# Three token blocks of 384, 352 and 352, sample-state products in array halves, and a four-bank output projection

## The edit

The token blocks become 384, 352 and 352. The products that read the sample states write 32 output rows for four sequences in each of two column groups of the array, in turn, in place of 64 rows for eight sequences. The sample tokens' x and B are copied twice (`pair_rows`, on GpSimd), so that the transposes give them on partitions 0 to 63 and again on 64 to 127, and the two state updates take their rows from one half each. The small masks (`bmask`, `bsel`, `triS`, `blkS`) and the sample tokens' dt are built for 128 rows. In the second SSD projection the third block's tiles 1, 2 and 3 go to the banks `A[1]`, `A[2]` and `A[3]`, without a wait for `G[2]`.

```diff
-TH = ((0, 368), (368, 736), (736, T))
+TH = ((0, 384), (384, 736), (736, T))
...
+        def ybank(m, c):
+
+            w = TH[c][1] - TH[c][0]
+            return (A[m] if c == 2 and 0 < m < 4 else G[c])[:, 0:w]
...
+            def pair_rows(g):
+
+                pool.wait_ge(conv_done, g * 6 + 6)
+                alone(pool)
+                pool.tensor_copy(xbt[:, 0:XT, :].rearrange("p m (s n) -> p m s n", s=2),
+                                 xs[:, :, SEQ:T].unsqueeze(2).to_broadcast([P, XT, 2, NS]))
+                pool.tensor_copy(xbt[:, XT, :].rearrange("p (s n) -> p s n", s=2),
+                                 bc[:, 0, SEQ:T].unsqueeze(1).to_broadcast([P, 2, NS])).then_inc(xe_done, 1)
...
                     if k == 9:
+                        pair_rows(g)
                         for c in range(3):
                             spread_xe(g, c)
...
-                        dve.tensor_tensor(bm[:, :, :], bcb[0:NS, 0:P].unsqueeze(1).to_broadcast([NS, DB, P]),
-                                          bmask[:, :].unsqueeze(2).to_broadcast([NS, DB, P]), ALU.mult).then_inc(cmbm, 1)
+                        dve.tensor_tensor(bm[:, :, :], bcb[:, 0:P].unsqueeze(1).to_broadcast([P, DB // 2, P]),
+                                          bsel[:, :].unsqueeze(2).to_broadcast([P, DB // 2, P]), ALU.mult).then_inc(cmbm, 1)
...
-                    dve.tensor_tensor(sprod[k % 3][:, 0:w], gap(c), cols(rs, c), ALU.mult).then_inc(g_free[c], 1)
+                    dve.tensor_tensor(sprod[k % 3][:, 0:w], ybank(m, c), cols(rs, c), ALU.mult).then_inc(g_free[c], 1)
...
                     for m in range(XT):
-                        pe.transpose(A[0][0:n, m * P:(m + 1) * P], xs[:, m, o:o + n], ident[:, :])
-                    pe.transpose(A[1][0:n, 0:P], bc[:, 0, o:o + n], ident[:, :])
+                        pe.transpose(A[0][:, m * P:(m + 1) * P], xs[:, m, o:o + n] if c < NT else xbt[:, m, :], ident[:, :])
+                    pe.transpose(A[1][:, 0:P], bc[:, 0, o:o + n] if c < NT else xbt[:, XT, :], ident[:, :])
...
-                    for b in range(DB):
-                        pe.matmul(A[3][0:NS, hp * P:(hp + 1) * P], cm[:, b * NS:(b + 1) * NS], s0t[:, b, :],
-                                  start=b == 0, stop=b == DB - 1)
+                    for b in range(4):
+                        for i in range(2):
+                            pe.matmul(A[3][32 * i:32 * i + 32, hp * P:(hp + 1) * P], cm[:, 160 * i + 32 * b:160 * i + 32 * b + 32],
+                                      s0t[:, 4 * i + b, :], start=b == 0, stop=b == 3)
                     for i in range(2):
-                        mm = pe.matmul(A[1 + 3 * i][:, :], xe[0:NS, hp * P:(hp + 1) * P],
-                                       bm[:, 4 * i:4 * i + 4, :].rearrange("p b n -> p (b n)"), start=True, stop=True)
+                        rows = slice(NS * i, NS * i + NS)
+                        mm = pe.matmul(A[1 + 3 * i][:, :], xe[rows, hp * P:(hp + 1) * P],
+                                       bm[rows, :, :].rearrange("p b n -> p (b n)"), start=True, stop=True)
...
-                    tile(10 + GT + m // 2, yH, yL, XT, use(12 + GT + m), only=c, w=2 * P, m0=m % 2 * P)
+                    tile(10 + GT + m // 2, yH, yL, XT, use(12 + GT + m), only=c, w=2 * P, m0=m % 2 * P,
+                         dst=ybank(m, c) if c == 2 and 0 < m < 4 else None)
```

More of the change, by code:

```diff
@@ L143, in trunk @@
         smaskS = at("smaskS", [NS, NS])
-        bmask = at("bmask", [NS, DB])
+        bmask = at("bmask", [P, 2 * DB])
+        bsel = at("bsel", [P, DB // 2])
         nrm = at("nrm", [P, 48])
@@ L185, in trunk @@
         biasc = small[0:SH, 0:1]
-        (dtT, tokd, ccd, triS, blkS), o = region(T0, "dt", [("dtT", [SH, T], F32), ("tok", [P, SG, NT + 1, 4, HG], F32), ("cc", [P, CT, 29], F32),
+        (dtT, tokd, ccd, triS, blkS), o = region(T0, "dt", [("dtT", [SH, T + NS], F32), ("tok", [P, SG, NT + 1, 4, HG], F32), ("cc", [P, CT, 29], F32),
                                                        ("triS", [P, P], F32), ("blkS", [P, P], F32)])
@@ L221, in trunk @@
         sprod = gpart
-        cm = at("cm", [P, DB * 72], off=T0 + 4096)
-        bm = at("bm", [NS, DB, P], off=scan0 + 2 * 4096)
+        cm = at("cm", [P, DB * 40], off=T0 + 4096)
+        bm = at("bm", [P, DB // 2, P], off=scan0 + 2 * 4096)
         (cr0, cr1, s0t), _ = region(T0, "ssd", [("cr0", [P, HG, P], F32), ("cr1", [P, HG, P], F32), ("s0t", [P, DB, P], F32)])
         cumrow = [cr0, cr1]
+        xbt = at("xbt", [P, XT + 1, P], off=T0 + 3 * T * 4)
+        assert T0 + 3 * T * 4 + (XT + 1) * P * 4 <= nc.sbuf_usable_end
         s0 = [s00, s01]
@@ L728, in _ @@
             pool.memset(tri[:, :], 1.0).then_inc(selfill, 1)
-            pool.memset(triS[:, :], 0.0).then_inc(selfill, 1)
-            pool.memset(blkS[:, :], 0.0).then_inc(selfill, 1)
-            pool.wait_ge(selfill, 9)
+            pool.wait_ge(selfill, 7)
             pool.affine_select(out=ident[:, :], in_=ident[:, :], compare_op=ALU.not_equal, fill=1.0, base=0,
@@ L741, in _ @@
                                pattern=[[1, P]], channel_multiplier=-1).then_inc(selfill, 1)
-            pool.wait_ge(selfill, 11)
+            pool.wait_ge(selfill, 9)
             pool.affine_select(out=smaskS[:, :], in_=smaskS[:, :], compare_op=ALU.is_ge, fill=NEG, base=0,
@@ L745, in _ @@
             pool.affine_select(out=bmask[:, :], in_=bmask[:, :], compare_op=ALU.is_ge, fill=0.0, base=0,
-                               pattern=[[-DS, DB]], channel_multiplier=1).then_inc(selfill, 1)
-            pool.wait_ge(selfill, 12)
+                               pattern=[[-DS, 2 * DB]], channel_multiplier=1).then_inc(selfill, 1)
+            pool.wait_ge(selfill, 10)
             pool.affine_select(out=bmask[:, :], in_=bmask[:, :], compare_op=ALU.is_ge, fill=0.0, base=DS - 1,
-                               pattern=[[DS, DB]], channel_multiplier=-1).then_inc(consts, 1)
+                               pattern=[[DS, 2 * DB]], channel_multiplier=-1).then_inc(consts, 1)
             pool.wait_ge(consts, 4)
[L751 to L754, removed]
+            pool.tensor_copy(blkS[:, :].rearrange("p (b i) -> p b i", i=DS),
+                             bmask[:, :].unsqueeze(2).to_broadcast([P, 2 * DB, DS])).then_inc(selfill, 1)
+            pool.wait_ge(selfill, 11)
+            for s in range(2):
+                pool.tensor_copy(bsel[NS * s:NS * s + NS, :], bmask[NS * s:NS * s + NS, 12 * s:12 * s + 4]).then_inc(selfill, 1)
+                pool.wait_ge(selfill, 12 + s)
+            pool.tensor_tensor(triS[:, :], blkS[:, :], tri[:, :], ALU.mult).then_inc(consts, 1)
             def split(n, u, kt, w, seq, guard=True, dst=None):
@@ L786, in spread_xe @@
             def spread_xe(g, c):
-                o, n = chunk(c)
                 pool.wait_ge(a_copied, g * 2 * NCH + 2 * (c + 1))
-                pool.tensor_tensor(xe[0:n, :].rearrange("p (h e) -> p h e", e=64),
-                                   xtok[0:n, :].rearrange("p (h e) -> p h e", e=64),
-                                   tokg[0:n, c, 2, :].unsqueeze(2).to_broadcast([n, HG, 64]), ALU.mult).then_inc(xe_done, 1)
+                pool.tensor_tensor(xe[:, :].rearrange("p (h e) -> p h e", e=64),
+                                   xtok[:, :].rearrange("p (h e) -> p h e", e=64),
+                                   tokg[:, c, 2, :].unsqueeze(2).to_broadcast([P, HG, 64]), ALU.mult).then_inc(xe_done, 1)
+            def pair_rows(g):
[5 more added lines that the diff above has]
+                                 bc[:, 0, SEQ:T].unsqueeze(1).to_broadcast([P, 2, NS])).then_inc(xe_done, 1)
             def used(k, g):
@@ L948, in _ @@
                 act.sem_inc(g_free[c], U_SSD)
-            act.wait_ge(selfill, 9)
+            act.wait_ge(selfill, 7)
             def dt_part(c):
@@ L955, in dt_part @@
                 act.wait_ge(dt_ps, c + 1)
+                if c == 2:
+                    act.activation(dtT[:, T:T + NS], DTB[c][0:SH, SEQ - TH[c][0]:T - TH[c][0]], ACT.Identity, bias=biasc, scale=1.0)
                 act.activation(cols(dtT, c), DTB[c][0:SH, 0:TH[c][1] - TH[c][0]], ACT.Identity, bias=biasc, scale=1.0).then_inc(dt_act, 1)
@@ L1044, in copy_in @@
                         act.wait_ge(b_ready, g * NT + c)
-                    act.copy(xtok[0:n, :], A[0][0:n, :]).then_inc(a_copied, 1)
-                    act.copy(bcb[0:n, 0:P + n], A[1][0:n, 0:P + n]).then_inc(a_copied, 1)
+                    act.copy(xtok[:, :], A[0][:, :]).then_inc(a_copied, 1)
+                    act.copy(bcb[:, 0:P + n], A[1][:, 0:P + n]).then_inc(a_copied, 1)
                 def carried(c):
@@ L1513, in _ @@
             full = [P, NT + 1, SH]
-            dve.memset(A[3][NS:P, NT * SH:(NT + 1) * SH], 0.0).then_inc(dt_dve, 1)
+            dve.sem_inc(dt_dve, 1)
             dve.wait_ge(dt_act, 6)
@@ L1649, in _ @@
                         dve.memset(cm[:, :], 0.0).then_inc(cmbm, 1)
```

(23 more changed lines are left out.)

## The computation

```python
def step(s, inp):
    xc, dtc, bc, cc = inp
    cum = jnp.cumsum(dtc * a, axis=1)
    ...
    y = jnp.einsum('btsgh,bsghp->btghp', w, xc)
    y = y + jnp.einsum('btgn,bghpn->btghp', cc, s) * jnp.exp(cum)[..., None]
    to_end = jnp.exp(cum[:, -1:] - cum) * dtc
    s = jnp.exp(cum[:, -1])[..., None, None] * s + jnp.einsum('bsgh,bsghp,bsgn->bghpn', to_end, xc, bc)
    return s, y
...
b_proj = y @ p['w_ssd_out']
```

## Baseline

| What | Before |
|---|---|
| Median of 3 runs | 2975.02 us (2965.24 to 2980.63) |
| Profiled execution: its time, its span | 2973.22 us, 2971.5 us |
| TensorE (PE) busy | 2840.4 us, 96% |
| Weight loads (PEld) busy | 2644.6 us, 89% |
| VectorE (DVE) busy | 1395.1 us, 47% |
| ScalarE (ACT), GpSimd (POOL) busy | 826.3 us, 828.5 us |
| Chain that ended last: PE | 90% of the span |
| Mean granted TensorE clock | 0.983 |

### One profiled run, no edit

How to read it: one execution, slowest core, us unless ns; L and a number is a source line. 1 busy time by engine, 2 the same in 40 slices (tenths; PEclk the granted TensorE clock), 3 DMA queues, 4 the chain that set the end, 5 groups by cost and what they waited for, 6 DMA issues and landing times.

```text
span 2971.5 us, 46421 instructions
## 1 busy us (share of the span) xinstructions
PE 2840.4 (96%) x17725; PEld 2644.6 (89%) x17725; DVE 1395.1 (47%) x2391; ACT 826.3 (28%) x1976; POOL 828.5 (28%) x546
## 2 busy tenths in 40 slices
PE   7999999999999999999999986879999999999997
PEld 5988998899999899999999973349999999999997
DVE  5485556647564753222323226667733333333334
ACT  5462154226314620232323232212410000000004
POOL 3342334233322424212112101024042222232322
PEclk9999999999999999999999988889999999999999
DMA  5544345334524442113131337783011111111111
GB/s 179 170 132 141 104 118 165 95 131 132 168 67 149 135 137 89 53 37 96 37 95 43 89 117 217 232 295 117 22 43 50 44 43 44 43 44 43 51 48 65
DMA packets 334137, 303.04 MB, mean 102 GB/s; under 512 B 26320, under 2 KB 302336, under 8 KB 332328
## 3 DMA queue, kind: packets, MB, share of 16 engines
q1 hardware_dynamic: 249464, 243.09, 26.7%
q10 hardware_dynamic: 84456, 56.93, 6.5%
HBM read 250.81 MB, written 102.91 MB: 119 GB/s over the span
## 4 chain that ended last, share of the span: by engine, by line
PE 90%; DVE 3%; DMA 3%; issue 2%; ACT 1%; POOL 1%; SPq 0%; DVEq 0%; ACTq 0%; POOLq 0%
PE ps L2153 24%; PE ps L2154 24%; PE ps L2155 24%; PE ps L2438 2%; PE ps L2417 2%; PE ps L2311 1%; PE ps L2307 1%; PE ps L2522 1%; PE ps L2358 1%; PE ps L2355 1%; PE ps L2429 1%; PE ps L2563 1%; PE ps L2310 1%; PE ps L2506 1%; DMA wraw<-in_w_out_dram 1%
## 5 line engine op out<-in xcount | busy, mean ns | idle before, releaser
L2153 PE MATMUL ps<-hH,wH 128*128 128x368 f32 (+1 forms) x2208 | 740.2, 335 | 5.4 <-issue 2.1
L2155 PE MATMUL ps<-hH,wL 128*128 128x368 f32 (+1 forms) x2208 | 723.0, 327 | 0.0
L2154 PE MATMUL ps<-hL,wH 128*128 128x368 f32 (+1 forms) x2208 | 722.5, 327 | 0.0
L766 POOL CAST wH<-wraw 128x1024 fp32r<-128x1024 f32 (+1 forms) x178 | 199.4, 1120 | 1588.6 <-PE ps L2155 1261.8
L768 POOL TENSOR_TENSOR wL<-wraw,wH 128x1024 fp32r<-128x1024 f32 (+1 forms) x178 | 444.4, 2497 | 14.3
L2153 PEld LDWEIGHTS ps<-hH,wH 128*128 128x128 f32 x2208 | 415.9, 188 | 30.5 <-issue 24.1
L2154 PEld LDWEIGHTS ps<-hL,wH 128*128 128x128 f32 x2208 | 416.1, 188 | 0.5
L2155 PEld LDWEIGHTS ps<-hH,wL 128*128 128x128 f32 x2208 | 415.4, 188 | 0.0
L2153 PE MATMUL ps<-mH,wH 128*128 128x368 f32 (+1 forms) x1128 | 371.2, 329 | 2.6 <-issue 2.6
L2154 PE MATMUL ps<-mL,wH 128*128 128x368 f32 (+1 forms) x1128 | 369.8, 328 | 0.8 <-issue 0.8
L2155 PE MATMUL ps<-mH,wL 128*128 128x368 f32 (+1 forms) x1128 | 369.6, 328 | 0.0
(11 more groups left out here) (398 smaller groups left out, 4615.1 us busy)
## 6 DMA issues: line engine op xcount, KB each, us to landing
wraw<-in_w_in_dram SPq DMA_DIRECT2D x92, 512.0 KB, 4.0
wraw<-in_w_up_dram SPq DMA_DIRECT2D x44, 512.0 KB, 3.8
ssdcr<-cum_scr ACTq DMA_DIRECT2D x32, 512.0 KB, 4.7
out_dram<-in_cache_kv_w_dram SPq DMA_DIRECT2D x16, 960.0 KB, 5.4
smkraw<-in_cache_kv_w_dram SPq DMA_DIRECT2D x45, 256.0 KB, 6.7
wraw<-in_w_down_dram SPq DMA_DIRECT2D x22, 512.0 KB, 3.6
smkraw<-in_cache_kv_w_dram SPq DMA_DIRECT2D x9, 1024.0 KB, 6.1
smvraw<-in_cache_kv_w_dram SPq DMA_DIRECT2D x35, 256.0 KB
```

The costliest lines, as they stand in the source:

```text
L766: pool.tensor_copy(hi, a).then_inc(w_hi, 1)
L2153: pe.matmul(dst, hi, cols(mH[:, k, :], c), start=k == 0, stop=False)
L2154: pe.matmul(dst, hi, cols(mL[:, k, :], c), start=False, stop=False)
L2155: last = pe.matmul(dst, lo, cols(mH[:, k, :], c), start=False, stop=k == kt - 1)
```

## Expected

TensorE, busy for 96% of the span, was taken to bound the kernel. The terms 30 + 11 - 2 = 39 us took 2975 us to 2936 us, range 2918 to 2954.

## Measured

The edit saved 1.5% of the run time.

The changed kernel takes 2931.92 us (median of 4 runs, 2930.81 to 2932.58), the kernel before beside it 2976.98 us (2965.24 to 2980.63). The ratio is 0.9851, with a 95% interval of 0.9833 to 0.9868: 45 us, or 1.5%, less. The span of the profiled execution falls from 2971.5 to 2930.9 us, by 40.6 us; executions of the kernel before lie up to 15 us apart, so medians and spans need not agree to the microsecond.

What follows compares the result with a forecast made beforehand.

Steps and rivals of the forecast that it cites:

- array halves: Sample states' reading products and state updates: if both pairs overlap, each stretch halves, about 1.9 us per head pair, 30 us.
- Row halves with 512 columns: State updates on rows 0 to 63 and 64 to 127: overlap not shown by any profile row, so less sure.
- the pace of the scan's products: Scan products alternating between two column halves start four records every 0.21 us; 16 reading records would take 0.84 us, not 1.89.
- Four banks: Third block's second projection: removes TensorE's 9.7 us idle for one bank and a little restart, about 11 us.
- Blocks: Token blocks: 384 + 352 + 352 columns should take as long as 368 + 368 + 352; nothing gained.
- a line through two column counts: Feed-forward products: 0.162 us for 352 columns, 0.168 us for 368; 16 columns cost about 7 ns.
- Added work: Transposes of 128 instead of 64 rows, a GpSimd copy per group and a little setup: about 2 us lost.
- The strongest way to the other side: First block's some 4,460 products: 10 ns more each gives back 45 us; without row-half overlap either, near 2995 us.

## Looking back

### Why the prediction was right, and where its terms were off

The forecast was 2936 us, 39 us less than before; measured were 2932 us and 45 us less (ratio 0.9851, 0.9833 to 0.9868). The two profiled executions differ by 40.6 us. The direction and the main terms were right.

**The main cause: array halves, forecast 30 us, 28.3 us in the trace.** The four head pairs of a group went from 69.9 to 62.9 us in each of four groups. Two products that use different parts of TensorE's array run at the same time. Shown by undoing each: with the column groups one after the other, 1.46 us in place of 1.00 for a head pair's reading products and a kernel 6.7 us slower; with both state updates on the same rows, 1.91 in place of 1.06 us and a kernel 15.8 us slower. Of the 1.74 us that a head pair saves, 0.85 come from the row halves, 0.46 from the column groups taking turns, and 0.43 were there without turns. Row halves with 512 columns, which the forecast held less sure, overlap more than the column groups do.

**The step that was mis-sized within it.** The forecast took the pace of the scan's products (0.84 us for as many records) and put the reading products at about half of 1.89 us; they take 1.00, and of the 0.89 us saved only 0.46 were lost again when the same products were issued one column group after the other. The other 0.43 stayed; that is about what the narrower weight loads save (16 loads, 109 ns each where they took 137), a cause that was argued and not tried. That the two together came out near the halving that was forecast is luck.

**Four banks: forecast 11 us, 12.1 us in the trace.** Tiles 1 to 3 of the third block start every 1.92 us in place of 2.89, and the second projection takes 49.1 us in place of 52.1 in each group. With this part alone the kernel took 2962.0 us against 2976.4, ratio 0.9958 (0.9944 to 0.9972). VectorE, which emptied the one bank, was not the pace, though close to it: with four banks its scaling and add take 1.87 us on average for a tile of the third block, against 1.92 us of TensorE.

**Blocks: "I expect nothing from it". True of the changed kernel, by luck.** The forecast drew a line through two column counts, as if a product's time hung on its columns alone. The new blocks alone brought about 8 us (2967.4 us, ratio 0.9972, 0.9961 to 0.9983), because a product of `mH` (rounded activations, as `yH`) by 384 columns takes 173.6 ns where the line through 160.2 (352 columns) and 168.4 (368) gives 176.6. The 168.4 is itself the mean of 167.7 in the first block and 169.1 in the second, whose place the new blocks change by 64 bytes as well; how much of the gain is that was not tried. In the changed kernel that was lost again: its larger masks lie ahead of `mH` and `yH` and move them by 64 bytes, at which 384 columns take 176.5 ns, what the line gives, and 352 take 161.3. With 64 unused bytes added to the new blocks alone, their gain was gone (ratio 0.9997, 0.9985 to 1.0009). With the masks put elsewhere in the changed kernel the paces came back (173.7 and 160.1 ns) and its feed-forward loop fell from 650.4 to 646.0 us; the whole kernel, at 2928.9 us, is not clearly faster (ratio 0.9841, 0.9820 to 0.9862).

**Added work: forecast 2 us, not found.** The start of the kernel is 0.6 us longer. The stretches that hold the larger transposes and the GpSimd copy are within 0.5 us of before, save one, which lost 4.1 us to a pause told of below, whose cause is open.

**The strongest way to the other side**, a product of 384 columns that costs 10 ns more than the line says, did not come: the slowest place, where the change put `mH`, gives 176.5 ns against the line's 176.6. Against the place before that is 3 ns more, and only for the operands that moved.

### What to carry to other kernels

Small products that use a part of the array's rows or columns gain when neighbours take turns between the parts: here 1.06 us in place of 1.91 for two row halves, and 1.00 in place of 1.46 for two column groups of 32. What the order alone is worth is found by issuing the same products in another order. Where a wait for one bank returns at each tile and the engine that empties it still has time to spare, a few idle banks can remove it, as they did here (9.7 us to 0). Before the sizes of blocks are judged by a line through two sizes, the third size is timed, and where a small tile grows, the tiles behind it are kept at their places, or the pace of the products that read them is compared.

### What the runs showed that was not expected

The pace of a product depends on where its moving operand lies. With `mH` and `yH` 64 bytes further on, their products take about 3 ns more in the first block (384 columns) and 2.1 to 2.6 ns more in the second (352); in the third (352) they stay within 0.3 ns. Why, and for which other places, was not tried.

In the changed kernel the first turn from a group to the next is 4.1 us longer. Windows of its trace: us, then busy time of PE, PEld, DVE, ACT and POOL (with counts), granted TensorE clock (PEclk), DMA share, GB/s.

```profile
330.00:335.70 5.70, 5.70 (x36) 5.43 (x35) 0.35 (x3) 0.45 (x1) 0.00 (x0) 1.00 0.70 247
335.70:339.30 3.60, 0.02 (x1) 0.00 (x1) 2.30 (x3) 1.83 (x3) 3.33 (x2) 1.00 0.39 86
339.30:343.70 4.40, 4.40 (x16) 4.40 (x17) 3.98 (x3) 0.00 (x0) 0.06 (x1) 0.61 0.97 229
343.70:348.00 4.30, 4.30 (x27) 4.30 (x27) 0.17 (x2) 0.48 (x1) 0.00 (x0) 1.00 0.80 310
```

TensorE stands still for 3.6 us between the first two tiles of the next group, and the profile names nothing that it waits for there (`issue`). The product behind the pause, in the changed kernel and then in the kernel before:

```profile
339.30 0.43 PE L2173 MATMUL ps<-hH,wH 128*128 128x384 f32 x1 [3.58 <-issue]
```

```profile
346.16 0.43 PE L2153 MATMUL ps<-hH,wH 128*128 128x368 f32 x1 [0.88 <-issue]
```

GpSimd splits a weight tile in the pause, but into the slot that the tile just done has left, for a tile further on, so TensorE does not wait for that. Behind the pause the granted clock is 0.61 on average over 4.4 us, in most of which 384-column products start 0.32 us apart in place of 0.17, the lower of the clock's two levels (1.2 GHz). Of the 4.1 us, 2.7 are the longer pause and some 1.4 the slower products, so the pause costs more than its length.

Why it is longer stays open. The kernel before, and those with the new blocks alone, with the 64 bytes added and with the four banks alone, pause 0.9 to 1.1 us at this place. The changed kernel and the three made from it pause 3.6 us, 2.9 with the masks moved, 2.6 with one row half and 1.0 with the column groups one after the other. So the change may lengthen it, though not each time; one profiled execution of each kernel does not tell.
